# Second weight tile of each norm rounded a stage ahead, its rest on GpSimd, and retention's four stages in one block

## The edit

At all eight norms ScalarE rounds the second tile of the next stage at the end of the old block, behind its square root (in the prologue behind the first tile), and the rest of that tile is the first instruction of GpSimd in the new block. ScalarE and VectorE skip that tile in the stage's first trip; VectorE waits for GpSimd's rest before its own next one, to keep the count in order. At the delta rule this takes the place of VectorE's rest before the barrier. Loops whose first trip differs are peeled.

Retention's four stages become classes with a method for each engine, called one behind the other in one block. The values use other banks (4, 5, 6 and 2, 3, 7 instead of 0 to 3 and 4 to 7). Waits that the barriers gave are now written out: SP waits for the norm's last rest before it loads the tables (they lie where the norm worked), VectorE and GpSimd wait for all evictions of the queries before they turn, ScalarE waits for both turns before the gates.

```diff
-    def split_lo(self, dve, w, i, j):
+    def split_lo(self, eng, w, i, j, on=None):
         s = self.slot(w, j)
-        dve.wait_ge(self.hi_ready, self.tile_no(w, i, j) + 1)
-        self.nc.vector.tensor_tensor(self.w_lo[:, s, 0:w.size], self.raw[:, s, 0:w.size],
+        eng.wait_ge(self.hi_ready, self.tile_no(w, i, j) + 1)
+        (on or self.nc.vector).tensor_tensor(self.w_lo[:, s, 0:w.size], self.raw[:, s, 0:w.size],
                                      self.w_hi[:, s, 0:w.size].bitcast(F32),
                                      ALU.subtract).then_inc(self.lo_ready, 1)
...
+class Project:
...
+    def gpsimd(self, pool):
+        if self.norm:
+            self.K.split_lo(pool, self.w, 0, 1, on=self.K.nc.gpsimd)
...
+        def trip(i, last, early=False):
+            for j in range(w.unroll):
+                if j and early:
+                    dve.wait_ge(K.lo_ready, K.tile_no(w, 0, 1) + 1)
+                if j or not early:
                     K.split_ahead(K.split_lo, dve, w, i, j, last)
...
@@ add_projected
-        if before and not isinstance(before, Up):
+        if before:
             @block.gpsimd
             def _(pool):
                 before.gpsimd(pool)
...
             if two_ahead:
-                K.split_hi(act, *K.after(w, w.trips - 1, w.unroll - 1, 2, True))
+                K.split_hi(act, *K.second_of_next(w))
...
-            if two_ahead:
-                K.split_lo(dve, *K.after(w, w.trips - 1, w.unroll - 1, 2, True))
...
@@ Up
+    def gpsimd(self, pool):
+        self.K.split_lo(pool, self.up, 0, 1, on=self.K.nc.gpsimd)
...
@@ prologue, ScalarE
                 K.split_hi(act, first_weights, 0, 0)
+                K.split_hi(act, *first_tile(first_weights, 1))
...
@@ Mixer (ab), and in the same way DeltaRule (gdn) and DilatedInputs (dsw)
     def gpsimd(self, pool):
         K, nc, S = self.K, self.K.nc, self.S
+        K.split_lo(pool, *self.tiles[1], on=nc.gpsimd)
         nc.gpsimd.memset(self.wg[:], 0.0).then_inc(S["cleared"], 1)
...
@@ retention
-            project(K, W["ret_k"], k, ALL, norm=norm)
-            project(K, W["ret_q"], q, ONLY_X, base=N_META)
-            values_and_rotation(K, W["ret_v"], v, v_last, q, k, spare)
-            project(K, W["ret_g"], gate, ONLY_X, base=N_META, func=ACT.Silu)
+            keys = Project(K, W["ret_k"], k, ALL, norm=norm)
+            queries = Project(K, W["ret_q"], q, ONLY_X, base=N_META)
+            values = ValuesAndRotation(K, W["ret_v"], v, v_last, q, k, spare, norm)
+            gates = Project(K, W["ret_g"], gate, ONLY_X, base=N_META, func=ACT.Silu)
+            with K.nc.Block() as block:
...
+                @block.gpsimd
+                def _(pool):
+                    keys.gpsimd(pool)
+                    values.gpsimd(pool)
...
+                @block.scalar
+                def _(act):
+                    for stage in (keys, queries, values):
+                        stage.scalar(act)
+                    act.wait_ge(*values.q_turned)
+                    act.wait_ge(*values.k_turned)
+                    gates.scalar(act)
...
+class ValuesAndRotation:
...
+    def place(self, j, b, first, end):
+        return self.K.ps[first:end, ((4, 5, 6), (2, 3, 7))[j % 2][b // 2], (b % 2) * 256:(b % 2) * 256 + self.w.cols]
...
+        sp.wait_ge(self.norm.S["lo"], self.norm.n["lo"] + DC + 1)
...
@@ the stages in front of a norm: ab_out, down_0, ret_out, gdn_out, down_2, dsw_out (down_1 had it)
-            add_projected(K, W["dsw_out"], y, ONLY_X, base=N_META, gate=gate, before=heads, stats=stats)
+            add_projected(K, W["dsw_out"], y, ONLY_X, base=N_META, gate=gate, before=heads, stats=stats, two_ahead=True)
```

More of the change, by code:

```diff
@@ L448, in vector @@
         rest(*pieces[-1])
[L451 to L469, removed]
-                    K.split_ahead(K.split_hi, act, w, i, j, last)
[L471 to L484, removed]
-                    K.split_ahead(K.split_lo, dve, w, i, j, last)
[L486 to L519, removed]
@@ L730, in scalar, with first, trip @@
         self.norm.scalar(act)
-        def trip(i, last):
+        def first(i, last):
+            trip(i, last, True)
+        def trip(i, last, early=False):
             for j in range(up.unroll):
                 o = i * up.unroll + j
-                K.split_ahead(K.split_hi, act, up, i, j, last)
+                if j or not early:
+                    K.split_ahead(K.split_hi, act, up, i, j, last)
                 act.wait_ge(K.tile_used, K.tile_no(up, i, j) + 1)
@@ L748, in vector, with first, trip @@
         self.norm.vector(dve)
-        def trip(i, last):
+        def first(i, last):
+            trip(i, last, True)
+        def trip(i, last, early=False):
             for j in range(up.unroll):
                 o = i * up.unroll + j
-                K.split_ahead(K.split_lo, dve, up, i, j, last)
+                if j and early:
+                    dve.wait_ge(K.lo_ready, K.tile_no(up, 0, 1) + 1)
+                if j or not early:
+                    K.split_ahead(K.split_lo, dve, up, i, j, last)
                 dve.wait_ge(sems["silu"], i * up.unroll + (n["silu"] + j + 1))
@@ L765, in vector @@
         if side is None:
-            K.over_tiles(dve, up, trip)
+            K.over_tiles_peeled(dve, up, first, trip)
         else:
-            K.over_tiles_unrolled(up, trip)
+            first(0, False)
+            for i in range(1, up.trips):
+                trip(i, i == up.trips - 1)
         dve.wait_ge(sems["lo"], n["lo"] + up.tiles)
@@ L1491, in scalar @@
         self.norm.scalar(act)
-        ahead(0)
         for c in range(2):
@@ L1626, in vector @@
         self.norm.vector(dve)
-        ahead(0)
         conv(0)
         conv(1)
+        dve.wait_ge(K.lo_ready, K.tile_no(*self.tiles[1]) + 1)
         ahead(1)
@@ L1871, in retention @@
             add_projected(K, W["ret_out"], y, ONLY_X, base=N_META, before=heads,
-                          stats=Squares(K, ONLY_X, heads.sq[:].rearrange("p c w -> p (c w)"), W["ret_out"]))
+                          stats=Squares(K, ONLY_X, heads.sq[:].rearrange("p c w -> p (c w)"), W["ret_out"]), two_ahead=True)
 LAST = 96
[L1878 to L1890, removed]
-        if b == QB:
[L1892 to L1898, removed]
@@ L1957, in values_and_rotation, with sync, scalar @@
-    K.outs_freed += w.tiles
+    def sync(self, sp):
+        K, w = self.K, self.w
+        sp.wait_ge(self.norm.S["lo"], self.norm.n["lo"] + DC + 1)
+        load_all(K, sp, [(self.cos, K.const["ret_cos"][:]), (self.sin, K.const["ret_sin"][:])], self.loaded)
+        K.over_tiles(sp, w, lambda i, last: K.loads(sp, w, i, last))
+    def scalar(self, act):
+        K, nc, w = self.K, self.K.nc, self.w
+        act.wait_ge(self.cleared, 1)
+        for t in range(w.tiles):
+            i, j = t // w.unroll, t % w.unroll
+            K.split_ahead(K.split_hi, act, w, i, j, i == w.trips - 1)
+            act.wait_ge(K.tile_used, K.tile_no(w, i, j) + 1)
+            for b, (view, first, end) in enumerate(self.views):
+                ins = nc.scalar.activation(self.dest(b, t), self.place(j, b, first, end), ACT.Copy)
+            ins.then_inc(K.psum_free, 1)
@@ new lines, in vector @@
+    def vector(self, dve):
+        K, nc, w = self.K, self.K.nc, self.w
+        turn = self.turns(self.q, N_META, "q")
+        for t in range(w.tiles):
+            i, j = t // w.unroll, t % w.unroll
+            K.split_ahead(K.split_lo, dve, w, i, j, i == w.trips - 1)
+            if t == 0:
+                dve.wait_ge(self.loaded, 32)
+                dve.wait_ge(K.psum_free, self.freed)
+            for dst, x, by, op in itertools.islice(turn, 3):
+                K.dve.link(dve, nc.vector.tensor_tensor(dst, x, by, op))
+        self.q_turned = (K.dve.sem, K.dve.n)
@@ new lines, in gpsimd, with tensor, trip @@
+    def gpsimd(self, pool):
+        K, nc = self.K, self.K.nc
+        nc.gpsimd.memset(self.v_last[:], 0.0).then_inc(self.cleared, 1)
+        pool.wait_ge(self.loaded, 32)
+        pool.wait_ge(K.psum_free, self.freed)
+        for dst, x, by, op in self.turns(self.k, 0, "k"):
+            K.pool.link(pool, nc.gpsimd.tensor_tensor(dst, x, by, op))
+        self.k_turned = (K.pool.sem, K.pool.n)
+    def tensor(self, pe):
+        K, nc, w = self.K, self.K.nc, self.w
+        def trip(i, last):
+            for j in range(w.unroll):
+                pe.wait_ge(K.lo_ready, K.tile_no(w, i, j) + 1)
+                pe.wait_ge(K.psum_free, i * w.unroll + (self.freed + j - 1))
+                hi, lo = K.weights(w, j, K.w_hi), K.weights(w, j, K.w_lo)
+                for b, (view, first, end) in enumerate(self.views):
+                    for c in range(w.rows):
+                        mm = split_products(nc, self.place(j, b, 0, end), view(K.h_hi, c), view(K.h_lo, c),
+                                            hi[:, c, :], lo[:, c, :], c == 0, c == w.rows - 1)
+                mm.then_inc(K.tile_used, 1)
+        K.over_tiles(pe, w, trip)
```

158 lines of the change are left out of this document (102 added, 56 removed).

## The program it belongs to

```python
def _rmsnorm(x, gain):
    xf = x.astype(F32)
    y = xf * lax.rsqrt(jnp.mean(xf * xf, axis=-1, keepdims=True) + RMS_EPS)
    return (y * gain.astype(F32)).astype(x.dtype)
...
h = h + mixer(_rmsnorm(h, gain_1))
h = h + _swiglu(_rmsnorm(h, gain_2), w_gu, w_down)
```

## Baseline

| what | value |
|---|---|
| median of three runs | 3074.26 us |
| lowest and highest | 3064.03 and 3074.32 us |
| the profiled execution, its own time | 3069.41 us |
| its span, first to last instruction | 3067.6 us |
| mean granted clock of TensorE | 0.979 |
| TensorE, VectorE, ScalarE, GpSimd busy | 96%, 47%, 36%, 3% |

### Profiler output for the unedited kernel

How to read it: one execution, slowest core, us unless ns; L and a number is a source line. 1 busy time by engine, 2 the same in 40 slices (tenths; PEclk the granted TensorE clock), 3 DMA queues, 4 the chain that set the end, 5 groups by cost and what they waited for, 6 DMA issues and landing times. The chain is left out here.

```text
span 3067.6 us, 39418 instructions
## 1 busy us (share of the span) xinstructions
PE 2941.2 (96%) x16406; PEld 2491.5 (81%) x16406; DVE 1441.6 (47%) x1613; ACT 1107.0 (36%) x1519; POOL 85.8 (3%) x92
## 2 busy tenths in 40 slices
PE   8999999999999899999998988999999999899999
PEld 8889999998976678888776787788887787778887
DVE  5664323334314544445475745544546755543322
ACT  5443332232232224331354534434223336443321
POOL 0000000003200000000000000000002000000000
PEclk9999999999999999999999999999999999899999
DMA  4112332223221235556421221455555221033322
GB/s 132 63 42 79 86 96 81 85 83 104 69 90 48 55 89 164 153 144 192 120 82 56 69 42 42 120 155 156 167 170 118 83 83 32 15 96 96 91 85 84
DMA packets 409377, 292.68 MB, mean 95 GB/s; under 512 B 24851, under 2 KB 388180, under 8 KB 409250
## 3 DMA queue, kind: packets, MB, share of 16 engines
q1 hardware_dynamic: 403210, 286.68, 32.0%
q0 software_dynamic: 1600, 3.55, 0.7%
q10 hardware_dynamic: 4440, 0.64, 0.2%
HBM read 286.16 MB, written 4.13 MB: 95 GB/s over the span
## 5 line engine op out<-in xcount | busy, mean ns | idle before, releaser
L197 DVE TENSOR_TENSOR w_lo<-w_raw,w_hi 128x2048 fp32r<-128x2048 f32 (+3 forms) x237 | 498.6, 2104 | 523.4 <-ACT w_hi L191 522.9
L191 ACT ACTIVATE w_hi<-w_raw 128x2048 fp32r<-128x2048 f32 (+3 forms) x237 | 416.2, 1756 | 261.7 <-PE ps L278 150.3
L276 PE MATMUL ps<-ffn_h_hi,w_hi 128*128 128x264 f32 (+1 forms) x1008 | 324.5, 322 | 3.1 <-DVE w_lo L197 3.1
L278 PE MATMUL ps<-ffn_h_hi,w_lo 128*128 128x264 f32 (+1 forms) x1008 | 323.8, 321 | 0.0
L277 PE MATMUL ps<-ffn_h_lo,w_hi 128*128 128x264 f32 (+1 forms) x1008 | 323.7, 321 | 0.0
L276 PE MATMUL ps<-up_act_hi,w_hi 128*128 128x512 f32 (+1 forms) x880 | 310.1, 352 | 0.1
L277 PE MATMUL ps<-up_act_lo,w_hi 128*128 128x512 f32 (+1 forms) x880 | 309.3, 351 | 0.0
L278 PE MATMUL ps<-up_act_hi,w_lo 128*128 128x512 f32 (+1 forms) x880 | 309.2, 351 | 0.0
L276 PE MATMUL ps<-up_h_hi,w_hi 128*128 128x512 f32 x672 | 265.8, 396 | 3.6 <-DVE w_lo L197 3.6
L278 PE MATMUL ps<-up_h_hi,w_lo 128*128 128x512 f32 x672 | 266.1, 396 | 0.0
L277 PE MATMUL ps<-up_h_lo,w_hi 128*128 128x512 f32 x672 | 265.8, 396 | 0.0
(11 more groups left out here) (581 smaller groups left out, 5623.1 us busy)
## 6 DMA issues: line engine op xcount, KB each, us to landing
mod_raw<-in_w_ada_dram SPq DMA_DIRECT2D x128, 384.0 KB, 3.7
w_raw<-in_ffn_w_gu_dram SPq DMA_DIRECT2D x88, 512.0 KB, 5.1
w_raw<-in_w_ffn_in_dram SPq DMA_DIRECT2D x88, 512.0 KB, 5.1
w_raw<-in_ret_w_in_dram SPq DMA_DIRECT2D x24, 1024.0 KB, 5.1
w_raw<-in_ffn_w_down_dram SPq DMA_DIRECT2D x32, 704.0 KB, 4.5
w_raw<-in_w_ffn_out_dram SPq DMA_DIRECT2D x32, 704.0 KB, 4.6
w_raw<-in_dsw_w_in_dram SPq DMA_DIRECT2D x18, 1024.0 KB, 4.9
w_raw<-in_gdn_w_in_dram SPq DMA_DIRECT2D x16, 1024.0 KB, 5.5
```

Of the source, the lines that this page charges most:

```text
L191: self.nc.scalar.activation(self.w_hi[:, s, 0:w.size], self.raw[:, s, 0:w.size], ACT.Copy).then_inc(self.hi_ready, 1)
L197: self.nc.vector.tensor_tensor(self.w_lo[:, s, 0:w.size], self.raw[:, s, 0:w.size], self.w_hi[:, s, 0:w.size].bitcast(F32), ALU.subtract). ...
L276: nc.tensor.matmul(out, w_hi, h_hi, start=first, stop=False)
L278: return nc.tensor.matmul(out, w_lo, h_hi, start=False, stop=last)
```

## On the chip

Run time stayed within half a per cent, up by 0.35%.

The changed kernel takes 3080.27 us (median of 11 runs, 3076.84 to 3083.00) against 3069.34 us (median of 11 runs, 3064.03 to 3074.32) for the kernel before in the same comparison: a ratio of 1.0035, with a 95% interval of 1.0028 to 1.0043. That is 10.9 us slower, a loss that lies inside the 0.5% which the prediction called no change. The forecast was 3087 us, 6.7 too high; 2.5 of that is the starting point alone (its sum was laid on a before that it took at 3071.9, halfway between the profiled time and the first median).

A forecast was written before the change was run, and what follows sets the result against it. TensorE, busy for 96% of 3067.6 us, was taken to bound the kernel. Held rests 26.0 plus clock 6.4, less waits 10.0 and retention 7.3, gave +15.1 us: 3087 us forecast, range 3062 to 3100.

The forecast's parts named there:

- the clock's term: At the eight norms, TensorE's clock runs low after the added idling: 6.4 us lost, half of 0 to 12.8.
- first rests held, eight norms: GpSimd's 4.5 us operation holds VectorE's first rest at each norm, delaying TensorE: 3.25 us each, 26.0 us lost.
- waits for the second tile, delta rule's barrier: TensorE's 8.0 us of waits at norms go, and delta rule's next block begins 2.0 us earlier: 10.0 us won.
- retention in one block: Three barrier waits in retention go, 5.7 us, plus 1.6 us of low clock behind the third: 7.3 us won.
- The form without a row: Rests at four norms with shift (L440), two SBUF inputs: not seen beside GpSimd, held 0 to 3.5 us, taken as 3.5.
- GpSimd not in the way (1): At the norms GpSimd does not hold VectorE's rests; only gains remain: -17.3 us, 3052 to 3057; chance 0.10.
- Only the norms without shift held (2): Only TENSOR_TENSOR rests at four norms without shift are held: about -1 us, 3068 to 3073; chance 0.10.
- A longer operation for the rounded type (3): GpSimd's rest at the norms exceeds 4.5 us, writing fp32r; at 6.8 us, +33.5, 3103 to 3108; chance 0.08.

The follow-up runs named there:

- the clears: Second tile's rest on VectorE behind the norm, plus five GpSimd memsets at each norm's block start: 3047.75 us, ratio 0.9933 against the kernel before.
- the version in which that was made true by moving the work: Changed kernel, but VectorE takes the second tile's rest behind the norm's last rest, GpSimd none: 3051.97 us, ratio 0.9945 against the kernel before.

## Review

### Why the prediction was right

The forecast (slower by 15, and just inside the 0.5%) held by its own mechanism: the first rests are held at all eight norms, TensorE stalls behind them, and the waits that go are too few to pay for it. Some of the closeness is luck: the clock's term was half of a wide range, and the last row but one was not forecast at all. The terms against what the traces and runs give:

| term | forecast, us | measured, us |
|---|---|---|
| first rests held, eight norms | +26.0 | +25.3 |
| TensorE's clock at the norms | +6.4 | +8.0 |
| waits for the second tile, delta rule's barrier | -10.0 | -9.7 |
| retention in one block | -7.3 | -6.9 |
| what is left over | 0 | about -6 |
| sum | +15.1 | +10.9 |

*The held rests.* From the first scale to the first low product the eight norms took 2.48 to 2.92 us and take 5.82 to 5.94: 25.3 more in sum, 3.16 each for the 3.25 forecast. The price of GpSimd's operation, scaled from one of 2112 elements, was 4.5 us; it takes 4.53. The rest begins 0.97 us behind the block's start as forecast, and is held for 3.39 us (L442) or 3.24 (L444). (L1734, which the prediction calls a sum, is a maximum; its two SBUF inputs are what the argument needs.)

*The form without a row.* L444 is held like L442 (3711 and 3737 ns for 472). By the Trainium skill, "SBUF — State Buffer", section "Who interferes with whom", the two exclude each other for the whole instruction when both read SBUF and VectorE has two inputs there, and a GpSimd instruction that only writes does not count. The runs agree with both halves: 3.66 to 3.89 us beside a subtraction at eight norms out of eight, 0.42 to 0.48 beside the clears.

*The gains.* The prediction took the waits as they stood and did not ask what they were made of; up to 5.1 us of them were table loads of ScalarE. Of the 8.0 us of waits 7.7 lay at the second tiles, and 2.0 were won at the delta rule's barrier (1.1 in the profiled execution, counted from the root); of retention, 6.9 by the run with that part alone. ScalarE's rounding and the earlier loads cost nothing that shows: at the norms where it is new in the old block and a spread can be compared (all but the first and the delta rule), the step from the end of TensorE's spread to the first scale is the same within 0.02 us.

*The clock.* The forecast took half of a wide range, 6.4 of 0 to 12.8; the same products need 8.0 us more of TensorE's time at the norms. The term was sized a little too low, and its way of counting was not quite right: it took the clock and the wait for the second tile as separate, and the run with retention's block alone shows that the wait covers some of the low clock.

*What the sum missed.* The four terms that were forecast make 25.3 + 8.0 - 9.7 - 6.9 = +16.7. The medians show +10.9, and the profiled executions +8.5 in span. In the two profiles the difference lies between the norms: all seven stretches but retention's take 2454.6 us before and 2447.5 after, and TensorE needs 8.7 us less busy time there for the same products (9.6 in the five of the table). The same products in less busy time are a matter of the granted clock. But these are single executions, and six other profiles, five of them with the same code between the norms, have 2449.9 to 2455.2 us for the same seven stretches. So no run shows that the change makes these stretches shorter; why the medians differ by less than the terms is open.

*The rivals.* GpSimd not in the way (1) falls at all eight norms; the version in which that was made true by moving the work, 3051.97, lies at the lower end of the 3052 to 3057 it was priced at, though 2.6 us of the waits are still there. Only the norms without shift held (2) falls with L444. A longer operation for the rounded type (3) falls with 4.53 us. It would have decided from 4.6 on, and since the sum came out lower than forecast, it would have needed more.

### What to carry to other kernels

GpSimd is not a free second VectorE: before a SBUF-reading operation is moved there, look at what VectorE does at that moment, and count its operations with two SBUF inputs as standing still for the whole of GpSimd's, with all that is queued behind them; clears on GpSimd, or VectorE operations with one SBUF input and one from PSUM, were not held here. When a tile is late by 1 to 2 us, it can be enough to take one step of its preparation ahead on an engine that is idle there (here ScalarE's), and leave the other where it was. Look also at what makes it late: here 1.28 us of the wait at each feed-forward's norm was a table load. Price such a change against the waits it can remove: here 10 us, against 3.2 us lost at each of eight norms.

### What the runs showed of the hardware that was not expected

A stall of some 3 us on TensorE costs more than itself: over the eight norms 18.1 us of added idle time came with 8.0 us of slower products, and filling the stall with useless products won back 7.2 us of the total. Two GpSimd operations one behind the other do not hold VectorE through both: it ends its held rest at the change from one to the other, and then the next one meets the second (3.81 and 4.05 us). And a wait and a low clock can cover one another: with TensorE at a higher clock, the same late tile was waited for 10.1 us instead of 8.0.
